# Extra TensorE products into an unread PSUM bank during the first two groups of w_in slabs

### What is the reference?

```python
h    = rmsnorm(x, pre_w)                       # x (8, 4096, 1024) f32
proj = h @ w_in                                # w_in (1024, 2816)
xc, bg, cg, gc, xp, gp, q, ga = jnp.split(proj, splits, axis=-1)
y_conv = bg * short_conv_causal(cg * xc, conv_w)
y_pool = multiscale_pool(xp, pool_w, pool_scale)   # windows 2, 4, 8, 16
y_att  = memory_attention(q, rmsnorm(mem, mem_norm_w), w_kv)   # 4 heads, 256 memory rows
y = jnp.concatenate([y_conv * jax.nn.silu(gc), y_pool * jax.nn.silu(gp),
                     y_att * jax.nn.silu(ga)], axis=-1) @ w_out
out = x + rmsnorm(y, post_w)
```

### What does the change do?

One bank of the ring is set aside after the seven blocks of `first_blocks`, and every later block moves on by one bank until it comes round. `idle` multiplies the identity by the first 512 columns of xT into that bank; nobody reads it. One such product is issued ahead of the wait for each of the eight slabs of the first group, and three ahead of the wait for each of the eight slabs of the second group in gc0: 32 in all, each 128x128 by 128x512 in bf16.

```diff
@@ psum_plan
         elif s[0] == "first":
             for name in FIRST:
                 take(("in", name, 0))
+            plan[("idle",)] = (at[0], 0, [freed[at[0]]], None)
+            at[0] = (at[0] + 1) % ring[0]
         elif s[0] == "in":
             take(s)
@@ block.tensor
+            def idle(b, n):
+
+                for _ in range(n):
+                    e.matmul(ps[:, b, :], lhsT=ident_b[:], rhs=xT[0][:, 0, :], start=True, stop=True)
+
             def first_blocks():
                 bs = [take(("in", name, 0)) for name in FIRST]
+                spare = take(("idle",))
                 for kb in range(KB):
+                    idle(spare, 1)
                     e.wait_ge(s_win[0][kb], 16)
                     if kb % 2 == 0:
                         read_out(("t", 0, kb // 2))
@@ inproj
                     if name == "gc0" and c == 0:
+                        idle(PL[("idle",)][0], 3)
                         e.wait_ge(s_win[1][kb], 16)
```

### What did one profiled run look like?

The page is one execution under the profiler, slowest core; times in us unless marked ns, Lnnn a source line. Parts: engine busy times, 40 slices in busy tenths (PEclk is TensorE's granted clock), DMA queues, the critical chain, the costliest instruction groups (busy, mean ns, idle before and its releaser), DMA issues.

```text
span 509.4 us, 8057 instructions; the slowest of 8 cores (504.3 to 509.4 us)
## 1 busy us (share of the span) xinstructions
PE 470.2 (92%) x2289; PEld 208.5 (41%) x2289; DVE 329.8 (65%) x487; ACT 274.3 (54%) x526; POOL 34.2 (7%) x85
## 2 busy tenths in 40 slices
PE   1779969998759999999999999999999999999993
PEld 1336434533324434443444434443444434443441
DVE  3202895825587817885579638883688648752975
ACT  5335557774635467447564577436654653447252
POOL 5800100100000100010000000010000000000000
PEclk9988999999979999999999999999999999999998
DMA  7999998407515921187116911384118221411124
GB/s 199 155 161 170 268 226 229 147 0 121 211 43 124 251 121 43 68 209 260 44 41 133 314 51 75 97 224 186 42 41 193 98 84 41 137 72 42 42 82 166
DMA packets 45117, 66.37 MB, mean 130 GB/s; under 512 B 27809, under 2 KB 30994, under 8 KB 45074
## 3 DMA queue, kind: packets, MB, share of 16 engines
q1 hardware_dynamic: 39680, 56.93, 36.9%
q0 software_dynamic: 5360, 8.91, 11.7%
q10 hardware_dynamic: 34, 0.01, 0.0%
HBM read 51.68 MB, written 16.78 MB: 134 GB/s over the span
## 4 chain that ended last, share of the span: by engine, by line
PE 82%; DVE 6%; DMA 5%; issue 3%; POOL 2%; ACT 2%; DVEq 0%; ACTq 0%; POOLq 0%
PE ps_all L335 53%; PE ps_all L434 22%; DMA w_in_sb<-w_in 4%; PE ps_all L399 2%; POOL w_in_sb L966 2%; PE ps_all L411 2%; PE ps_all L417 1%; DVE tpost L876 1%; DMA xin<-x 1%; DVE sB L817 1%; ACT xT L521 1%; PE ps_all L344 0%; DVE sA L817 0%; DVE sA L822 0%; DVE sA L813 0%
## 5 line engine op out<-in xcount | busy, mean ns | idle before, releaser
L335 PE MATMUL ps_all<-xT,w_in_sb 128*128 128x512 bf16 x1352 | 305.8, 381 | 5.2 <-DMA w_in_sb<-w_in 2.9
L335 PEld LDWEIGHTS ps_all<-xT,w_in_sb 128*128 128x128 bf16 x1352 | 129.5, 99 | 168.8 <-issue 24.7
L434 PE MATMUL ps_all<-w_out_sb,YT 128*128 128x512 bf16 x512 | 117.2, 384 | 10.1 <-DVE tpost L876 10.1
L876 DVE SCALAR_TENSOR_TENSOR tpost<-ps_all,rstd_y,postw_bc 128x1024 f32<-128x1024 f32 x32 | 41.0, 1282 | 81.7 <-ACT rstd_y L497 81.7
L434 PEld LDWEIGHTS ps_all<-w_out_sb,YT 128*128 128x128 bf16 x512 | 49.8, 99 | 72.8 <-issue 15.9
L489 ACT ACTIVATE junk<-ps_all 128x1024 bf16<-128x1024 f32 x32 | 32.7, 1023 | 76.2 <-PE ps_all L434 76.2
L817 DVE SCALAR_TENSOR_TENSOR sB<-sA,wcol 128x525 f32<-128x525 f32 (+1 forms) x48 | 36.5, 760 | 5.0
L883 DVE TENSOR_TENSOR xr<-tpost,xr 128x1024 f32<-128x1024 f32 x28 | 34.3, 1225 | 5.2 <-DVE tpost L876 5.2
L489 ACT ACTIVATE junk<-xin 128x1024 bf16<-128x1024 f32 x32 | 33.7, 1053 | 4.2 <-DMA xin<-x 3.0
L484 ACT ACTIVATE E<-ps_all 128x512 bf16<-128x512 f32 x64 | 34.7, 608 | 0.4 <-issue 0.2
L484 ACT ACTIVATE sgc<-ps_all 128x512 f32<-128x512 f32 x24 | 14.3, 597 | 29.3 <-PE ps_all L335 29.3
(11 more groups left out here) (85 smaller groups left out, 345.0 us busy)
## 6 DMA issues: line engine op xcount, KB each, us to landing
xin<-x SPq DMA_DIRECT2D x32, 512.0 KB, 9.2
xr<-x SPq DMA_DIRECT2D x28, 512.0 KB, 11.6
out<-xr SPq DMA_DIRECT2D x28, 512.0 KB, 2.6
w_in_sb<-w_in POOLq DMA_DIRECT2D x8, 288.0 KB, 27.4
out<-xin SPq DMA_DIRECT2D x4, 512.0 KB, 2.6
w_in_sb<-w_in POOLq DMA_DIRECT2D x8, 224.0 KB, 11.5
w_in_sb<-w_in POOLq DMA_DIRECT2D x8, 192.0 KB, 20.0
w_out_sb<-w_out POOLq DMA_DIRECT2D x5, 256.0 KB, 61.9
```

The costliest lines, as they stand in the source:

```text
L335: ins = e.matmul(ps[:, b, :], lhsT=weights(name, kb), rhs=xT[c % 2][:, kb, :], start=(kb == 0), stop=(kb == KB - 1))
L434: ins = e.matmul(ps[:, b + half, :], lhsT=YT[c % 2][:, kb, i * 128:(i + 1) * 128], rhs=w_out_sb[:, kb, half * 512:(half + 1) * 512], start ...
L876: e.scalar_tensor_tensor(out=tpost[:].rearrange("p (a f) -> p a f", a=2), in0=ps[:, b:b + 2, :], scalar=rstd_y[:, i:i + 1], in1=postw_bc[: ...
```

### What were the times without the change?

| | us or share |
|---|---|
| median of three runs | 510.48 |
| the profiled execution, its time | 510.91 |
| its span (slowest core, core 0) | 509.4 |
| spans of cores 0 to 3 | 509.4, 508.6, 506.3, 509.1 |
| spans of cores 4 to 7 | 504.6, 504.3, 506.1, 505.4 |
| TensorE busy | 470.2 (92%) |
| VectorE busy | 329.8 (65%) |
| ScalarE busy | 274.3 (54%) |
| L335 (products of w_in) waiting for w_in by DMA | 2.9 |

### What was expected?

TensorE's products, no longer slab DMA, were to set gc0's pace: on core 0, 1.8 to 3.0 us later less about 2.65 us of clock returned, so the slowest core changes little; 510.8 us predicted, range 509.0 to 512.6.

### Did it help?

The kernel now needs 0.57% more time.

The changed kernel takes 513.0 us (median of 7 runs, 511.98 to 513.48) against 510.48: a ratio of 1.0057, interval 1.0039 to 1.0075. It is slower, by 2.5 us between the medians and 2.9 us (2.0 to 3.8) by the interval, and outside the predicted range of 509.0 to 512.6.

The account below looks back on a forecast made before the run.

Parts of the forecast that it names:

- The eight new products of the first group find some 1.2 us of waiting: First group on TensorE: 1.7 us of new products partly fill 1.2 us of waiting, so gc0 begins 0.5 to 1.7 us later.
- gc0's last product begins 31 products, 6.7 us, after gc0 begins, and by then every slab has come: gc0 on core 0: new products, not DMA, set the pace; last product at 38.9 to 40.1 us, 1.8 to 3.0 later.
- The clock stays up and gives back about 2.65 us on core 0: gc0's last nine products and the transposes: with no pause left, the upper clock returns 1.9 + 0.75 us.
- core 0's net: Core 0, later last product of gc0 against clock time given back: 0.85 us less to 0.35 us more.
- Core 5's shorter waits cost it no clock: gc0 on core 5 before the change: shorter waits leave the clock up, the last nine products taking 2.10 us.
- The shift reaches the end: After gc0: xp0 follows on TensorE and its VectorE chain is busy until the next chunk's hb, so the shift carries through.
- The slowest core changes little; core 5 loses about 3 us, but ends 5 us before core 0: Whole kernel: slowest core's time changes little, perhaps core 1 (1 to 2.2 us more) replacing core 0; core 5 stays early.
- If the clock falls anyway, 514 us: Strongest way to a slower end: new products run partly at half pace, nothing comes back; slower by over 0.5%, chance 0.14.

### Why was the prediction wrong, point by point?

The main cause: the change gives TensorE more work than there were waits to fill. It adds 32 products of 0.216 us (6.9 us) and starts the first group 0.75 us later. On the mean of the eight cores gc0 so began 1.9 us later, and from there to its last product went 6.69 us on every core, in place of 2.8 to 6.1 (4.4 on the mean), the time that the slabs had taken to come. gc0's last product came at 39.3 to 40.9 us in place of 35.0 to 38.3: 4.2 us later on the mean. The clock gave back only part, and only on four cores (two others made up 0.5 and 1.1 us further on, in waits of VectorE that went); the transposes of the next chunk came 3.1 us later on the mean. Shown by dose: with the 24 products in gc0 taken out the kernel took 510.0 us, with six to a slab in place of three 518.7, against 513.0 as changed and 510.4 before (25 runs).

- "The eight new products of the first group find some 1.2 us of waiting." This step failed: there was no waiting in the first group, only the lower clock at its start. The row that was read, 51 products in 12.43 us, is the group cut short by its window; whole, on core 0 and on core 5 before the change:

```profile
17.33 14.52 PE L317 MATMUL ps_all<-xT,w_in_sb 128*128 128x512 bf16 x56 [1.49 <-DVE xT L771]
...
16.81 13.95 PE L317 MATMUL ps_all<-xT,w_in_sb 128*128 128x512 bf16 x56 [1.49 <-DVE xT L771]
```

One by one, the products of core 0 start 0.427 us apart until 21.9 us and 0.216 apart from then on, with no gap; gc0 begins at 31.68 us, and these 14.35 us are what eleven products at 0.427 and 45 at 0.216 come to, within 0.1 us. Core 5 needs 13.8 us, with about eight at the slower pace. The Trainium skill, "TensorE: Matmul & The Clock Gate", section "Wait — 56ns, not 53.3ns?", gives 426.7 and 215.7 ns from start to start for 512 columns at the two levels; this trace agrees with both, at 0.427 and 0.216 us.
- The start of the first group was left out of the sum. The spare bank is the one that holds the last pair of transposed blocks of xT, which ScalarE reads last, and its wait was put ahead of the whole group. After the last transposes the group waited for ScalarE: 2.24 us of idle in place of 1.49 for VectorE, on every core. Together with the first point, gc0 on core 0 began 2.23 us later (33.91 against 31.68 us), and not 0.5 to 1.7. Left out together, the first group's eight products and the bank's wait made the kernel 1.9 us faster (511.1 us), the mean core 2.3.
- "gc0's last product begins 31 products, 6.7 us, after gc0 begins, and by then every slab has come." Right: 33.91 to 40.60 us, 6.69, and no wait for w_in on any core. It came after the forecast 38.9 to 40.1 us only because gc0 began later.
- "The clock stays up and gives back about 2.65 us on core 0." Right: from gc0's last product to gc2's first, 6.33 us became 3.73, 2.60 less; the granted clock from 35 to 40 us was 1.00 in place of 0.56. But core 0's net came to 0.92 us more, not between 0.85 less and 0.35 more, by the first two points.
- "Core 5's shorter waits cost it no clock." The rows of all cores don't bear this reason out: core 6, with 2.13 us of waits in gc0, ran the nine products in 3.79 us, and cores 4 and 5, with 2.45 and 2.38 us, in 2.10. Why one core lost its clock and another did not is left open here.
- "The shift reaches the end." Right: the transposes of chunk 1 follow gc0's last product after 31.97 us on all eight cores, within 0.01 us; core 0 came to them 0.98 us later.
- "The slowest core changes little; core 5 loses about 3 us, but ends 5 us before core 0." This was the second failure. In the profiled executions core 0's own span grew by only 0.3 us (509.4 to 509.7), but the clock had nothing to give back to the four cores that had kept it: gc0's last product came 5.4 us later on core 5 and 5.3 on core 4. The eight spans lay between 504.3 and 509.4 us before and between 508.6 and 510.4 after, so that no core was early any more. Nor is core 0 the slowest as a rule: in the 24 compared executions of the kernel before, each of the eight cores was the slowest at least once. Over all compared runs the mean core became 3.5 us longer and the slowest 2.7, where the sum from core 0 alone gave nothing.
- "If the clock falls anyway, 514 us." The time came near it, by another way: in the profiled execution no core fell to the lower clock in gc0.

Two other accounts are excluded. The moved ring of banks shows no cost: kernels that keep it took 509.8 us (one product to a slab of gc0, none in the first group) and 510.0 us (the first group's eight alone). The latter also shows that the first group's part alone is not the loss, since a TensorE that comes later to gc0 only waits less there. Nor does the clock later on lose the time: from the transposes of chunk 1 to the end the eight cores took 437.4 us on the mean after the change and 437.6 before.

### What carries over to other kernels?

Work that fills a wait is free only up to the wait, and on every core: read the waits of all cores, those with the shortest too, and size the filling by them. Here eight products in place of 32 took 509.8 us, against 510.4 before the change: no worse, and hardly better. Before an excess over the best pace is called waiting, look at the starts of single products, since a lower clock looks the same in a long row; and look whether the window has cut the row. And when scratch space is taken, ask whose reader it waits for; put that wait behind the first work that doesn't need it.

### What did the runs show of the hardware that was not expected?

- After the change the granted clock in the windows of core 0 reads 1.00 from 16 to 26 us, although the products of the first group start at half the later pace (0.427 against 0.216 us) until about 22 us. The trace's records of the clock explain it: on core 0 the first one begins at 22.1 us, at full clock, just where the pace rises (before the change, at 21.9 us). Ahead of the first record the column shows 1.00 and measures nothing; there the pace of the products is the only sign. In gc0 the same column does show the fall (0.56, with 0.425 us to a product on core 0 before). The Trainium skill, "TensorE: Matmul & The Clock Gate", section "Seeing it yourself", warns that the records of the clock's changes can be unreliable; in this trace the records that exist agree with the pace, and only the time ahead of the first has none.
- With the first group's eight products alone, and none in gc0, TensorE came later to gc0, its waits for w_in there were 0 to 1.3 us, and all eight cores kept the upper pace through gc0 in the profiled execution, where four of eight had lost it before. The mean core was 0.4 us shorter over all compared runs, hardly more than the noise; that the clock is the reason is not shown.
- The remainder from the transposes of chunk 1 to the end differs by up to 3 us between cores (436 to 439 over the six profiled executions, but only 437.2 to 437.8 with the change as it is). It seems to go with the clock: cores whose later falls to the lower level have the same places and lengths in the trace mostly agree within 0.4 us. No run tested this.
